# A gated-recurrence mixer whose three pipelined blocks are put into another order

**Profiler page.** One profiled execution on the slowest core, in us unless ns is written; L12 is line 12 of the kernel. 1 busy time (PEld: TensorE's weight loads), 2 busy tenths in 40 slices (PEclk: granted clock), 3 DMA queues, 4 the chain that ended last, 5 costly groups with the idle time before them and its releaser, 6 DMA issues.

```text
span 4366.4 us, 53133 instructions; the slowest of 8 cores (4356.8 to 4366.4 us)
## 1 busy us (share of the span) xinstructions
PE 3829.7 (88%) x18448; PEld 1770.7 (41%) x18448; DVE 1756.3 (40%) x2756; ACT 1336.1 (31%) x2211; POOL 304.1 (7%) x360
## 2 busy tenths in 40 slices
PE   4987999998786789999959789999978767899998
PEld 1433344444443334444424333444444433344443
DVE  3551422325656414223445514222266654242234
ACT  2224310015555243110232243110155542521102
POOL 0000000001333000000000000000013330000000
PEclk9999999999997899999969999999999988999999
DMA  5223112220110221222342221222201103112222
GB/s 127 49 43 55 30 31 38 39 45 14 27 32 1 55 42 34 37 38 39 72 141 51 46 49 30 39 39 39 39 13 37 20 16 63 29 30 39 39 39 78
DMA packets 36836, 188.16 MB, mean 43 GB/s; under 512 B 4192, under 2 KB 8416, under 8 KB 16608
## 3 DMA queue, kind: packets, MB, share of 16 engines
q0 software_dynamic: 20160, 146.81, 18.9%
q1 hardware_dynamic: 16416, 37.95, 2.8%
HBM read 314.77 MB, written 16.78 MB: 76 GB/s over the span
## 4 chain that ended last, share of the span: by engine, by line
PE 74%; DVE 8%; ACT 8%; issue 5%; DMA 3%; POOL 1%; SPq 0%; DVEq 0%; ACTq 0%; another core or an unknown queue 0%; POOLq 0%
PE ps L438 28%; PE ps L372 22%; PE ps L402 8%; PE ps L590 6%; PE ps L508 5%; DVE hT_sb L353 4%; ACT F_sb L526 2%; DMA xT_sb<-xT 2%; PE ps L344 1%; POOL F_sb L784 1%; ACT B_sb L342 1%; ACT L667 1%; PE ps L531 1%; DMA F_sb<-memT 1%; DVE aT_sb L792 1%
## 5 line engine op out<-in xcount | busy, mean ns | idle before, releaser
L438 PE MATMUL ps<-hT_sb,slot 128*128 128x512 bf16 x5632 | 1218.5, 379 | 0.0
L372 PE MATMUL ps<-aT_sb,slot 128*128 128x512 bf16 x4864 | 1059.2, 380 | 1.5 <-DVE aT_sb L792 1.5
L438 PEld LDWEIGHTS ps<-hT_sb,slot 128*128 128x128 bf16 x5632 | 551.3, 98 | 665.2 <-issue 1.6
L372 PEld LDWEIGHTS ps<-aT_sb,slot 128*128 128x128 bf16 x4864 | 476.0, 98 | 573.3 <-issue 5.3
L444 ACT ACTIVATE F_sb<-ps 128x512 f32<-128x512 f32 x352 | 210.2, 597 | 1431.1 <-PE ps L438 1417.9
L376 DVE TENSOR_TENSOR xT_sb<-ps,xT_sb 128x512 f32<-128x512 f32 x640 | 435.2, 690 | 505.0 <-PE ps L372 505.0
L446 DVE TENSOR_TENSOR aT_sb<-ps,F_sb 128x512 bf16<-128x512 f32 x352 | 243.1, 692 | 943.5 <-PE ps L438 943.5
L342 ACT ACTIVATE B_sb<-xT_sb 128x512 bf16<-128x512 f32 x448 | 247.6, 617 | 585.5 <-PE ps L344 436.3
L590 PE MATMUL ps<-hT_sb,slot 128*128 128x512 bf16 x1536 | 398.5, 412 | 10.6 <-ACT F_sb L598 10.6
L344 PE MATMUL ps<-B_sb,onesb 128*128 128x512 bf16 (+1 forms) x480 | 183.7, 436 | 232.1 <-ACT B_sb L342 195.7
L353 DVE SCALAR_TENSOR_TENSOR hT_sb<-xT_sb,cst_sb,F_sb 128x512 bf16<-128x512 f32 x384 | 287.1, 751 | 185.0 <-ACT F_sb L350 150.0
(11 more groups left out here) (92 smaller groups left out, 2477.1 us busy)
## 6 DMA issues: line engine op xcount, KB each, us to landing
slot<-wp POOLq DMA_DIRECT2D x140, 1024.0 KB, 8.8
xT_sb<-xT SPq DMA_DIRECT2D x16, 1024.0 KB, 21.2
outT<-xT_sb SPq DMA_DIRECT2D x64, 256.0 KB, 4.3
F_sb<-memT SPq DMA_DIRECT2D x32, 128.0 KB, 2.1
ctab_sb<-ctab SPq DMA_DIRECT2D x1, 128.0 KB, 2.4
cst_sb<-cst SPq DMA_DIRECT2D x1, 60.0 KB, 2.1
```

The source lines that it names most:

```text
L372: P.pe(lambda e, kc=kc, mo=mo, pb=pb, ts=ts: e.matmul(psb[pb][:], lhsT=slot[:, kc, mo * 128:(mo + 1) * 128], rhs=aT[:, kc, ts], start=(kc ...
L438: P.pe(lambda e, kc=kc, pb=pb, co=co, ts=ts: e.matmul(psb[pb][:], lhsT=slot[:, kc, co:co + 128], rhs=hT[:, kc, ts], start=(kc == 0), stop= ...
```

**Timings so far.**

- median of 3 runs: 4366.69 us (4364.76 to 4368.42)
- profiled execution: 4367.96 us, span 4366.4 us on the slowest core
- TensorE busy: 3829.7 us, 88% of the span
- VectorE, ScalarE, GpSimd busy: 40%, 31%, 7%
- granted TensorE clock, whole span: 0.953 on the slowest core
- the same from 1160 to 1240 us, inside the first mixer: 0.91
- VectorE in the mixer: one scan; the two mask products; one gain; one decay: 1.337; 0.675 and 0.428; 0.417; 0.512 us
- ScalarE in the mixer: the square before a sumsq; a Ln and an Exp of close; turn's copy; a Ln of logs: 0.592; 0.588 and 0.630; 1.007; 0.802 us

**Computes.**

```python
def _gla_chunk_step(state, inp):
    q, k, v, logg = inp
    b = jnp.cumsum(logg, axis=2)
    o_inter = einsum('bhtk,bhkv->bhtv', q * exp(b), state)
    dec = where(tri, b[:, :, :, None, :] - b[:, :, None, :, :], -inf)
    attn = einsum('bhtk,bhsk,bhtsk->bhts', q, k, exp(dec))
    o_intra = einsum('bhts,bhsv->bhtv', attn, v)
    b_last = b[:, :, -1:, :]
    new_state = exp(b_last)[..., None] * state + einsum('bhsk,bhsv->bhkv', k * exp(b_last - b), v)
    return new_state, o_inter + o_intra

def hgrn2_mixer(h, w_in, w_out, g_norm, lb):
    q, f, i, og = split(h @ w_in, 4)
    q = silu(q);  g = lb + (1 - lb) * sigmoid(f);  k = 1 - g;  logg = log(g)
    o = scan(_gla_chunk_step, ...)          # 8 heads, key and value width 128
    o = rmsnorm(o, g_norm) * silu(og)
    return o @ w_out
```

**Change tried.** The period begins at `powers` in place of the f projections. The projections f, q and og are made for unit n+2, the i projection stays with unit n+1, the state chain (outer, reads_out, gain, decay) of unit n moves into period n, and the second half of the closing norm stays one period later. Transposes (`turn`) and the first masked products (`attn` 0) now have f0 before them and f1 after them, and `finish` comes after `attn` 0. `powers` and the second square come ahead of i0, sumsq 1 between i0 and i1. The Tanh of f is recorded apart from its matmuls, behind the `logs` of the unit before it. The loop starts at -2. On TensorE the order becomes: i0, sumsq 1, i1, f0, turn, attn 0, f1, outer 0, q0, reads 0, q1, attn 1, reads 1, og0, outer 1, reads 2, og1, sumsq 0, reads 3. No arithmetic is added or left out.

```diff
-        def d_f(u, h):
-            t = TH[u % 2][h]
-            pb = fm_block(u, 0, 256 + h * 128)
+        fbank = {}
+        def d_f(u, h):
+            fbank[h] = fm_block(u, 0, 256 + h * 128)
+        def e_f(u, h):
+            t, pb = TH[u % 2][h], fbank[h]
             P.act(lambda e: e.activation(out=F(t), in_=psb[pb][:], func=AF.Tanh, scale=0.5), ...)
...
         def period(n):
-            d = n + 1 if n + 1 < NU else None
-            b = n - 1 if n >= 1 else None
-            m = n if 0 <= n < NU else None
+            b, m, d, e = at(n - 1), at(n), at(n + 1), at(n + 2)
+            powers(m)
+            square(1)                  # of unit b
+            d_i(d, 0)
+            start_state(m)
+            sumsq(1)                   # of unit b
             queries(m)
             close(b, 0); close(b, 1)
             d_i(d, 1)
+            d_f(e, 0)                  # with the weight slots of e
             turn(m)
+            attn(m, 0)
             finish(b, 0); finish(b, 1)
+            d_f(e, 1)
+            outer(m, 0)
             logs(d)
+            e_f(e, 0); e_f(e, 1)
+            d_q(e, 0)
+            reads_out(m, 0); gain(m, 0); decay(m, 1)
+            scan(d, 0)
+            d_q(e, 1)
+            attn(m, 1)
+            reads_out(m, 1); gain(m, 1); decay(m, 2)
+            scan(d, 1)
+            d_og(e, 0)
+            square(0)
+            outer(m, 1)
+            reads_out(m, 2); gain(m, 2); decay(m, 3)
+            centre(d)
+            d_og(e, 1)
+            sumsq(0)
+            reads_out(m, 3); gain(m, 3)
...
-        for n in range(-1, NU + 1):
+        for n in range(-2, NU + 1):
             period(n)
```

**Estimate beforehand.** The prediction took the order of TensorE's queue to set the mixer's time. Half a microsecond a period and some 10 us a sequence at the ends made about 30 us in all, giving 4338 us, range 4290 to 4380.

**Outcome.** The kernel now needs 1.1% more time.

The changed kernel is slower: the ratio to the kernel before is 1.0114, with a 95% interval of 1.0082 to 1.0146. Its runs took 4410.1, 4410.3 and 4429.3 us against 4366.9 us (4364.8 to 4368.4) before. The profiled execution took 4410.3 us.

What follows compares the result with a forecast made beforehand.

Steps and rivals of the forecast that it cites:

- the waits before the transposes and behind the masks: TensorE's old mixer waits, 1.63 us before the transposes and 2.60 us for the first products' masks, predicted to go.
- one gap of about 5.5 us: TensorE's wait before sumsq 1 in each mixer period, predicted to replace the old waits.
- the chain up to sumsq 1: Path from attn 1 to sumsq 1 through the other engines in a mixer period, estimated at 12 us.
- TensorE's blocks in front of the wait: TensorE work between attn 1 and sumsq 1, put at only 6 to 6.5 us to fill the chain.
- the table load waits with its function: On ScalarE before the exponentials: a 1.28 us table load that waits for GpSimd's 1.90 us subtraction as they do.
- the sum of a period: One changed mixer period added up from its parts, predicted at 23 to 24 us, against 23.69 us before.
- the gain of half a microsecond a period: Saving claimed for each steady mixer period, some 24 of them over both sequences.
- 1.25 for the clock: Extra time per mixer period from TensorE's slow clock after the gap, put at some 1.25 us.
- The items listed for it: Attn 1 to sumsq 1: masks 1.1, gain/decay 0.9, scan 1.3, gain/decay/centre 2.3, subtraction 1.9, load/exponentials/square about 4.2 us.
- The blocks from sumsq 1 back to attn 1: Five projection blocks and small products on TensorE in the rest of the mixer period, put at about 10.3 us.
- its way to the slower side: Clock stays down through two projection blocks after the gap: period about 25 us, time about 4385 us; slower had chance 0.18.
- The ends: The unfilled last two mixer periods of each sequence, predicted to share their chains better and save some 10 us a sequence.

**Why the prediction was wrong.**

The forecast was 4338 us, faster by 0.7%; the change made the kernel 1.1% slower, 4410 us and more.

**The main cause.** The change gathers TensorE's waits of a mixer period into one of about 5.5 us, before the product sumsq 1, and that is more than the old waits together. It also costs more clock: behind it TensorE runs at 1.2 GHz (granted clock 0.50), the next block of the i projection takes 3.44 us in place of 1.91, and in every other period the f block behind that is slow too (2.81 us in place of 1.89). In the first mixer, as the median of the eight cores from the first transposes to those of unit 14, the period grew from 23.7 to 25.4 us. TensorE's waits of 0.35 us and more grew from 4.9 to 6.0 us of it, and the time in which it works from 18.8 to 19.4. The products are the same, so about 1.1 us of the growth is waiting and about 0.6 the lower clock.

Two runs show the wait as a cause. With the second scan alone put earlier, the wait at sumsq 1 fell to 2.75 to 2.96 us and the kernel took 4329.0 us; with sumsq 1 alone put behind the i block, the wait fell to 3.7 us and the kernel took 4346.7 us. Another run shows the price of the clock: with 3.5 us of repeated products put in front of the wait, TensorE stood idle for only 2.0 us, the clock mostly stayed at 1.00, and the kernel took 4364.7 us with 98 us of work more. That is the time of the kernel before, but it does not make the clock the whole cause, because the kernel before pays for its clock as well: 3.14 us for an f block in place of 1.89.

**What was right.** The forecast said that the waits before the transposes and behind the masks would go, and they went. It said that one gap of about 5.5 us would come before sumsq 1, since its square stands behind the powers, which wait for the subtraction behind the second scan; 5.48 us were measured there, with these releasers, and the two runs that shorten the wait bear that reading out. That the size is right is luck: the chain up to sumsq 1 is 0.8 us longer than was put, TensorE's blocks in front of the wait take 7.3 us (1159.08 to 1166.41) in place of 6 to 6.5, and the two misses cancel. Right too is the reading that the table load waits with its function: the load started 0.07 us after the subtraction's end (1165.69 + 1.90 = 1167.59, load at 1167.66).

**The step that failed** is the sum of a period, "23 to 24 us, almost the old one", and with it the gain of half a microsecond a period. It was put together as 12 us from attn 1 to sumsq 1, 10.3 from there back to attn 1, and 1.25 for the clock, 23.55 in all. From the first transposes to those of unit 14 (1048.41 to 1405.68 us) the changed kernel took 25.52 us a period, against 23.80 before (1047.85 to 1381.08). Every term was too small:

- The chain from attn 1, the second masked products, to sumsq 1 takes 12.8 us (1159.08 to 1171.89). The items listed for it add up to 11.7, not 12. Of the difference, 0.6 us lies between the start of attn 1 and the end of its masks, 1.71 us in the trace, where the masks alone were counted (1.1); 0.34 us is the second scan, put at 1.3, which takes 1.64.
- The blocks from sumsq 1 back to attn 1 take 10.60 us at the full clock (1188.60 to 1199.20 in the run with repeated products), 0.3 more than put. There 0.46 us is a new wait of q1 for the Tanh, which now stands behind the logarithms and so frees its PSUM bank late.
- The clock takes 25.52 - 12.8 - 10.6 = 2.1 us, where 1.25 was taken over from a wait half as long. The forecast had named this as its way to the slower side, the clock down into a second block, with 25 us a period and about 4385 us, but only as the less likely case. It came in every other period: where f0 takes 2.7 us or more the period is about 26.2 us. Where f0 is not slow it is still 25.1, above the forecast.

The end of those masks in the changed kernel, from VectorE's timeline:

```profile
1160.36 0.43 DVE L733 TENSOR_TENSOR B_sb<-ps,maskb 64x256 bf16<-64x256 f32 x1
```

The forecast's own numbers could have shown this. TensorE makes the same products in a period as before, so a gap of 5.5 us in place of waits of 2.60 and 1.63, at the same price for the clock, makes the period 1.3 us longer and not shorter. The forecast also left out a third wait of the old period, 0.82 us before the first masked products. With it the old waits come to 5.05 us; the new ones, 5.48 and 0.45, come to 5.93 in the period shown. From TensorE's timeline of before:

```profile
1190.77 0.38 PE L720 MATMUL ps<-gqk_sb 128*128 128x128 bf16 x4 [0.82 <-DVE gqk_sb L681]
```

At the full clock the sum of the changed kernel's period is 23.4 us, so even then the change gains little against the 23.80 of before, which include a price for the clock.

**The ends** were put at some 10 us a sequence. From the transposes of unit 14 to those of unit 15 the time fell from 20.9 to 18.4 us, and from there to the output projection from 13.8 to 11.8: 4.4 us. Together: 14 periods x 1.72 us - 4.4 + 0.6 at the start is 20.3 us a sequence, 41 us for two, of the 42.4 us between the two spans.

A page bears on the clock: the Trainium skill, "TensorE: Matmul & The Clock Gate", section "HAM oscillation — how this bites in real kernels", describes a loop in which TensorE waits for data in every tile and so starts every tile at the lower clock. This trace agrees: the granted clock is 0.50 behind the wait, from 1172.3 to 1173.9 us, and 0.86 in the mean from 1080 to 1330 us, against 0.92 in the kernel before and 0.98 with the repeated products.

**What to carry to other kernels.**

Filling a wait by moving blocks in an in-order queue can move it to the next product whose input is late, as it did here; before such a change, follow the whole loop once round, over all engines, and look for the place where the moved blocks are now missing. Then add up the engine's period twice, as a path and as work plus waits plus the price of the clock: the work stays the same, so a new wait that is longer than the old ones together makes the period longer. A chain that starts late is better shortened where it starts than covered: the second scan put ahead of work that doesn't need it gave 4329.0 us, the wait covered with products 4364.7 us.

**What the runs showed of the hardware that was not expected.**

- Work that nobody needs can save time: 98 us of repeated products made the changed kernel 46 us faster. The granted clock stayed at 1.00 over most of the shortened waits; its mean in the mixer rose from 0.86 to 0.98.
- Waits of nearly the same length cost differently. Behind 2.96 us of idle time the i block took 2.71 us, behind 2.75 us it took 1.91. With the repeated products it took 3.17 us behind a wait of 1.99 in one period (1163.45) and 1.91 behind the same 1.99 in another (1212.02). A wait of this size has no fixed price here.
- VectorE is slower beside GpSimd. In the first mixer of the changed kernel the 20 scans that run while GpSimd makes a decay take 1.63 to 1.64 us, and the 12 others 1.20 to 1.22; before, 9 of 32 ran beside it, and the mean of the scans rose from 1.337 to 1.479 us by the new order. The Trainium skill, "SBUF — State Buffer", section "Who interferes with whom", says that a VectorE instruction with two inputs in SBUF contends with GpSimd's reads; these rows agree, since the scan has two such inputs. From the timelines of VectorE and of GpSimd:

```profile
1182.52 1.22 DVE L642 TENSOR_TENSOR_SCAN F_sb<-F_sb,zcol 128x512 f32<-128x512 f32 x1
...
1186.79 1.64 DVE L642 TENSOR_TENSOR_SCAN F_sb<-F_sb,zcol 128x512 f32<-128x512 f32 x1
```

```profile
1181.59 0.61 POOL L695 TENSOR_TENSOR gT<-gU,gdm 128x256 f32<-128x256 f32 x1 [5.76 <-DVE gU L700]
1186.55 0.80 POOL L695 TENSOR_TENSOR gT<-gU,gdm 128x256 f32<-128x256 f32 x1 [4.34 <-DVE gU L700]
```

The first decay has ended when the scan starts, the second runs beside it.
